# A 256-token two-block transformer kernel: parameter loads moved later, the second silu moved behind the key decays, zero products at the router, the last rows scaled and turned before their root

## The edit

- GpSimd issues its parameter loads only after the first k slab has arrived.
- ScalarE evicts the first slab of g, then computes the context key decays and the first direction's decays, then the second slab of g (two more table loads), then the rest; VectorE multiplies the first direction's decays before it copies the turned keys.
- TensorE runs four products with an all-zero operand (128x512 each), added into the four banks of the expert sum: two between the ranking matmuls, two behind them.
- For the last 128 tokens of the last layer, TensorE turns x to token order before the up projection's summed part (ScalarE copies it to xtok). At the end VectorE multiplies the down result by its gain feature by feature, TensorE turns that while the squares are summed with a one-column product per 128 features, and one operation on each half of the features applies the root and adds xtok. The last store is in two halves.

```diff
-            by_token("krc", (e1, e2), "krc_ready")
+            by_token("krc", (e1, e2), 1)
...
+            def add_nothing(banks):
+
+                for z in banks:
+                    mm(PS[:, z, :], ytok[:, 0:P], ytok[:, 0:512], start=False, stop=True, skip_group_check=True)
+
             pe.wait_ge(S("chosen"), 1)
             mm(PS[:, b, 0:32], C("before"), m32[0][:, 0], start=True, stop=False, skip_group_check=True)
             for o in (32, 64):
                 mm(PS[:, b, o:o + 32], C("ones"), m32[0][:, 0], start=False, stop=False, skip_group_check=True)
+            add_nothing((0, 1))
             pe.wait_ge(S("chosen"), 2)
             mm(PS[:, b, 64:96], C("ones"), m32[0][:, 1], start=False, stop=False, skip_group_check=True)
             mm(PS[:, b, 32:64], C("before"), m32[0][:, 1], start=False, stop=True, skip_group_check=True).then_inc(psum_full, 1)
+            add_nothing((2, 3))
...
+                if l + 1 == LAYERS:
+                    pe.wait_ge(S("x_new"), due("x_new", 4))
+                    for g in range(2):
+                        turn(("xt", g), [xT[:, 4 * g + k, th(1)] for k in range(4)])
...
-            tail_sums[0]()
-            for g in range(2):
-                out_turned(1, g, ph3.bank(pe, ("xo", 1, g)))
+
+            b_ft = [ph3.hold(pe, ("ft", g)) for g in range(2)]
+
+            def scaled_turned(ks):
+
+                pe.wait_ge(S("f_scaled"), ks[-1] // 2 + 1)
+                for k in ks:
+                    last = nc.tensor.transpose(PS[:, b_ft[k // 4], th(k % 4)], fT[:, k, th(1)], C("ident"))
+                return last
+
+            def token_sums(ks):
+
+                pe.wait_ge(S("sq_f"), due("sq_f", 9 + ks[-1] // 2))
+                for k in ks:
+                    last = mm(PS[:, bt1, 0:1], fsq[:, k, th(1)], C("one"), start=(k == 0), stop=(k == KT - 1))
+                return last
+
+            scaled_turned(range(4)).then_inc(S("f_turned"), 1)
+            token_sums(range(6))
+            scaled_turned(range(4, 6))
+            token_sums(range(6, KT)).then_inc(psum_full, 1)
+            scaled_turned(range(6, KT)).then_inc(S("f_turned"), 1)
...
+            sp.wait_ge(S("out_copied"), 2)
+            sp.dma_start(out_T[0:P, :], outt[:, 0, :]).then_inc(out_done, 16)
+            for g in range(2):
+                sp.wait_ge(S("out_copied"), 3 + g)
+                sp.dma_start(out_T[P:2 * P, 512 * g:512 * (g + 1)], outt[:, 1, 512 * g:512 * (g + 1)]).then_inc(out_done, 16)
+            sp.wait_ge(out_done, 48)
...
+            silu_of_g(0)
             inv = 1.0 / GATE_NORM
             log_exp_table()
-
             for d, e in ((0, e1), (1, e2)):
                 act.wait_ge(S("krc_arg"), d + 1)
-                A(e, e, ACT.Exp, scale=inv).then_inc(S("krc_exp"), 1)
+                A(e, e, ACT.Exp, scale=inv).then_inc(S("key_decays"), 1)
+            act.wait_ge(S("decays"), 1)
+            A(dec, lastx, ACT.Exp, scale=inv).then_inc(S("dec_ready"), 1)
+            decays_of(0)
+            nc.scalar.preload_act_table_set("silu_and_others")
+            silu_of_g(1)
+            log_exp_table()
+            act.wait_ge(S("krx_arg"), 1)
+            A(e1, e1, ACT.Exp, scale=inv).then_inc(S("key_decays"), 1)
+            act.wait_ge(S("cumb_ready"), 1)
+            decays_of(1)
+            A(e2, e2, ACT.Exp, scale=inv).then_inc(S("key_decays"), 1)
...
+            b = ph3.read(act, ("end_sums", 1))
+            link(A(rcol, PS[:, b, 0:1], ACT.Ln, scale=1.0 / D, bias=C("eps")))
+            A(rcol, rcol, ACT.Exp, scale=-0.5).then_inc(S("rs_ready"), 1)
...
+            for g in range(4):
+                if g == 3:
+                    b = ph3.read(dve, ("xo", 0, 0))
+                    V.tensor_copy(outt[:, 0, 0:512], PS[:, b, :]).then_inc(S("out_copied"), 1)
+                dve.wait_ge(S("sq_f"), due("sq_f", 9 + g))
+                b = ph3.place(("down", g))
+                for k in (2 * g, 2 * g + 1):
+                    ins = V.tensor_scalar(fT[:, k, th(1)], down_second(k), cl("g_ffn_post_2", k), None, ALU.mult)
+                ins.then_inc(psum_free[b], 1)
+                ph3.freed(dve, ("down", g))
+                dve.sem_inc(S("f_scaled"), 1)
...
+            dve.wait_ge(S("rs_ready"), due("rs_ready", 6))
+            for g in range(2):
+                dve.wait_ge(S("f_turned"), g + 1)
+                V.scalar_tensor_tensor(outt[:, 1, 512 * g:512 * (g + 1)], PS[:, ph3.place(("ft", g)), :], rcol,
+                                       xtok[:, 512 * g:512 * (g + 1)], ALU.mult, ALU.add).then_inc(S("out_copied"), 1)
...
             pool.wait_ge(S("zeroed"), 2)
+            pool.wait_ge(wl[where1[("k", 0)]], 32 + 16)
             for dst, src in PARAMS[N_FIRST:]:
                 pool.dma_start(dst, src).then_inc(params_in, 16)
```

More of the change, by code:

```diff
@@ L463, in build @@
         rsf = E3.take(T)
+        xtok = A3.view[:, 20480:20480 + D]
+        rcol = m8k[:, 0, 0:1]
         assert A2.at <= 20480
@@ L698, in _, with by_token @@
             project("g", 1, "g", hx)
-            def by_token(name, src, waits):
+            def by_token(name, src, count):
                 for d in range(2):
-                    pe.wait_ge(S(waits), d + 1)
+                    pe.wait_ge(S("keys_decayed"), count + d)
                     for t in range(TT):
@@ L721, in _ @@
                          lambda t, h=2 * hp + i: vtok[:, t, h * 256:(h + 1) * 256]) for i in range(2)], TT)
-            by_token("krx", (e1, e2), "krx_ready")
+            by_token("krx", (e1, e2), 3)
             pe.wait_ge(S("qdki_ready"), 4)
@@ L838, in _ @@
             h2_sums(ph2.bank(pe, ("ms2", 1)), 1)
-            pe.wait_ge(S("moe_zeroed"), 1)
+            pe.wait_ge(S("zeroed"), 3)
             pe.wait_ge(S("mod_added"), 3)
@@ L1451, in _ @@
                     last_unit3[where3[("down", j)]] = ("down", 3)
-                count = due("part_sums", 13 if l + 1 < LAYERS else 11)
+                count = due("part_sums", 13)
                 tail_sums = [lambda n=n, b=bt1, c=count + 2 * n: half_sums(b, n, 1, c) for n in range(2)]
-            tail_sums[0]()
-            for g in range(2):
-                out_turned(1, g, ph3.bank(pe, ("xo", 1, g)))
+            b_ft = [ph3.hold(pe, ("ft", g)) for g in range(2)]
[14 more added lines that the diff above has]
+            scaled_turned(range(6, KT)).then_inc(S("f_turned"), 1)
         @block.sync
@@ L1624, in _, with silu_of_g @@
                   scale=float((GDK // GH) ** -0.5)).then_inc(psum_free[b], 1)
-            for j in range(2):
+            def silu_of_g(j):
                 for g in range(2):
@@ L1629, in _, with decays_of @@
                       ACT.Silu).then_inc(psum_free[b], 1)
+            def decays_of(d):
+                A(qd[:, d], cum[:, d, :, T:2 * T], ACT.Exp, scale=inv).then_inc(S("qdki_exp"), 1)
+                A(ki[:, d], cum[:, d, :, T:2 * T], ACT.Exp, scale=-inv).then_inc(S("qdki_exp"), 1)
+            silu_of_g(0)
             inv = 1.0 / GATE_NORM
@@ L1639, in _ @@
                   ACT.Copy).then_inc(psum_free[b], 1)
[L1641 to L1650, removed]
             for d in range(2):
@@ L1916, in gelu @@
                     A(gcv[:, j % 2, 0:2, :], gcv[:, j % 2, 0:2, :], ACT.Gelu_apprx_tanh).then_inc(S("gelu_ready"), 1)
+                if l + 1 == LAYERS:
+                    for g in range(2):
+                        b = ph3.read(act, ("xt", g))
+                        A(xtok[:, 512 * g:512 * (g + 1)], PS[:, b, :], ACT.Copy).then_inc(psum_free[b], 1)
                 two = lambda b: PS[:, b, 0:T].rearrange("p (i c) -> p i c", i=2)
@@ L1940, in _ @@
                     half_root("end_sums", 1, 0, 3)
-                else:
-                    b = ph3.read(act, ("xo", 0, 1))
-                    A(outt[:, 0, 512:1024], PS[:, b, :], ACT.Copy).then_inc(S("out_copied"), 1)
                 for g in range(4):
+                    if g == 3 and l + 1 == LAYERS:
+                        b = ph3.read(act, ("xo", 0, 1))
+                        A(outt[:, 0, 512:1024], PS[:, b, :], ACT.Copy).then_inc(psum_free[b], 1)
+                        ph3.freed(act, ("xo", 0, 1))
+                        act.sem_inc(S("out_copied"), 1)
                     squares_of_down(g, 1)
-                half_root("end_sums", 0, 1, 0, l + 1 == LAYERS)
                 if l + 1 < LAYERS:
+                    half_root("end_sums", 0, 1)
                     squares_of_x(7, 1)
                     half_root("end_sums", 1, 1, 4)
-                else:
-                    b = ph3.read(act, ("xo", 1, 1))
-                    A(outt[:, 1, 512:1024], PS[:, b, :], ACT.Copy).then_inc(S("out_copied"), 1)
+            b = ph3.read(act, ("end_sums", 1))
+            link(A(rcol, PS[:, b, 0:1], ACT.Ln, scale=1.0 / D, bias=C("eps")))
+            A(rcol, rcol, ACT.Exp, scale=-0.5).then_inc(S("rs_ready"), 1)
         @block.vector
@@ L2040, in _, with decayed @@
             for d, e in ((0, e1), (1, e2)):
```

(34 more changed lines are left out.)

## The computation

```python
def _gla_final_state(k, v, log_a):                      # for the context, both directions
    cum = jnp.cumsum(log_a, axis=2)
    k_rem = k.astype(jnp.float32) * jnp.exp(cum[:, :, -1:, :] - cum)
    return jnp.einsum('bhtd,bhtv->bhdv', k_rem, v.astype(jnp.float32))
...
    q_dec = qc * jnp.exp(cum)                           # _gla_chunked, for the tokens
    k_inv = kc * jnp.exp(-cum)
    k_rem = kc * jnp.exp(last - cum)
...
    y_gla = jnp.matmul(o * jax.nn.silu(g), w_gla_br)    # _mixer_out
...
    for e in range(N_EXPERTS):                          # _hier_moe: group top 1, then top 2 in it
        hid = jax.nn.silu(jnp.matmul(t, w1[e])) * jnp.matmul(t, w3[e])
        out = out + combine[:, e:e + 1] * jnp.matmul(hid, w2[e])
...
    for l in range(DEPTH_2):                            # second_block
        h = rmsnorm(x, g_mix_pre[l])
...
        x = x + rmsnorm(mix, g_mix_post[l])
        h = rmsnorm(x, g_ffn_pre[l])
        x = x + rmsnorm(conv_geglu_ffn(h, ffn_w_up[l], ffn_conv[l], ffn_w_down[l]), g_ffn_post[l])
    return x
```

## Where the time went without the edit

| | |
|---|---|
| profiled execution: time / span | 1790.34 us / 1788.3 us |
| TensorE (PE) busy | 1718.6 us, 96% of the span |
| VectorE (DVE), ScalarE (ACT), GpSimd (POOL) busy | 735.7, 316.0, 180.6 us |
| granted TensorE clock, whole span | 0.989 |
| GpSimd's software queue q0 | 1216 packets, 0.89 MB, 0.2% of 16 engines' span |
| DMA rate, first two slices of 44.7 us | 343 and 277 GB/s |
| DMA rate, slices 11 to 19 (expert stage), but one | 427 to 428 GB/s |
| GpSimd issues parameter loads | from 2.51 us to 21.26 us after the start |
| first matmul of the projection k | starts at 42.36 us |
| transposes that wait for all parameter loads | start at 71.98 us |
| L845, four zero products of 128x512 at full clock | 3.60 us |

### Profiler output for the unedited kernel

The page is one execution under the profiler, slowest core; times in us unless marked ns, Lnnn a source line. Parts: engine busy times, 40 slices in busy tenths (PEclk is TensorE's granted clock), DMA queues, the critical chain, the costliest instruction groups (busy, mean ns, idle before and its releaser), DMA issues.

```text
span 1788.3 us, 25334 instructions
## 1 busy us (share of the span) xinstructions
PE 1718.6 (96%) x10888; PEld 1327.3 (74%) x10888; DVE 735.7 (41%) x1394; ACT 316.0 (18%) x524; POOL 180.6 (10%) x130
## 2 busy tenths in 40 slices
PE   5999999999999999999999999999999999999997
PEld 2436788884545454545598989999899898999987
DVE  3006333141111111111259544698146844469913
ACT  2003212021000000000114222111011422211101
POOL 4000000000000000000101210452000121044200
PEclk9999999998999999999999999999999999999999
DMA  9772412565999999999642122445433212244540
GB/s 343 277 274 103 138 51 95 179 248 237 428 428 428 427 427 427 428 427 428 251 142 95 48 95 95 139 147 187 165 114 141 95 48 95 95 140 146 186 165 24
DMA packets 116714, 375.79 MB, mean 210 GB/s; under 512 B 12715, under 2 KB 62227, under 8 KB 101137
## 3 DMA queue, kind: packets, MB, share of 16 engines
q1 hardware_dynamic: 115236, 373.54, 54.4%
q0 software_dynamic: 1216, 0.89, 0.2%
q10 hardware_dynamic: 172, 0.05, 0.0%
HBM read 373.41 MB, written 1.05 MB: 209 GB/s over the span
## 4 chain that ended last, share of the span: by engine, by line
PE 74%; DMA 17%; DVE 7%; ACT 1%; issue 1%; SPq 0%; DVEq 0%
PE PS L581 25%; DMA ring<-in_moe_w_dram 15%; PE PS L1348 13%; PE PS L894 8%; PE PS L1402 6%; PE PS L1316 3%; PE PS L1291 3%; PE PS L1423 2%; PE PS L925 2%; PE PS L802 2%; PE PS L1006 1%; DMA ring<-in_w_in_dram 1%; DVE arena L2356 1%; PE PS L867 1%; PE PS L616 1%
## 5 line engine op out<-in xcount | busy, mean ns | idle before, releaser
L581 PE MATMUL PS<-arena,ring 128*128 128x256 f32 (+1 forms) x1344 | 312.4, 393 | 2.7 <-DMA ring<-in_w_in_dram 1.7
L581 PEld LDWEIGHTS PS<-arena,ring 128*128 128x128 f32 x1344 | 254.9, 191 | 55.1 <-issue 17.9
L894 PE MATMUL PS<-ring,arena 128*64 128x512 f32 x1024 | 225.1, 593 | 7.8 <-DMA ring<-in_moe_w_dram 6.8
L1348 PE MATMUL PS<-arena,ring 128*128 128x128 f32 x2016 | 226.1, 275 | 0.0
L1348 PEld LDWEIGHTS PS<-arena,ring 128*128 128x128 f32 x2016 | 225.9, 192 | 0.2
L894 PEld LDWEIGHTS PS<-ring,arena 128*64 128x64 f32 x1024 | 74.2, 137 | 155.5 <-issue 155.5
L925 PE MATMUL PS<-ring,arena 128*64 128x512 f32 x512 | 113.4, 595 | 0.5 <-ACT arena L1730 0.5
L1402 PE MATMUL PS<-arena,ring 128*128 128x256 f32 x512 | 111.5, 379 | 0.0
L1402 PEld LDWEIGHTS PS<-arena,ring 128*128 128x128 f32 x512 | 96.8, 190 | 12.9
L2274 DVE TENSOR_TENSOR arena<-arena,PS 128x512 f32<-128x512 f32 x16 | 16.9, 1054 | 215.0 <-PE PS L894 215.0
L581 PE MATMUL PS<-arena 128*128 128x128 f32 (+3 forms) x704 | 87.4, 282 | 6.8 <-DVE arena L2567 3.3
(11 more groups left out here) (394 smaller groups left out, 1976.9 us busy)
## 6 DMA issues: line engine op xcount, KB each, us to landing
ring<-in_moe_w_dram SPq DMA_DIRECT2D x96, 2048.0 KB, 16.5
ring<-in_w_in_dram SPq DMA_DIRECT2D x23, 2048.0 KB, 8.0
ring<-in_ffn_w_up_dram SPq DMA_DIRECT2D x44, 1024.0 KB, 7.5
ring<-in_w_mod_dram SPq DMA_DIRECT2D x24, 1024.0 KB, 9.8
ring<-in_ffn_w_down_dram SPq DMA_DIRECT2D x10, 2048.0 KB, 7.9
ring<-in_w_out_dram SPq DMA_DIRECT2D x4, 2048.0 KB, 8.0
ring<-in_w_gla_br_dram SPq DMA_DIRECT2D x2, 2048.0 KB, 7.6
ring<-in_w_o_dram SPq DMA_DIRECT2D x2, 2048.0 KB, 8.4
```

The lines of the kernel that those rows point to most:

```text
L581: last = mm(PS[:, b, place] if not isinstance(place, tuple) else PS[place[0], b, place[1]], lhsT(k), rhs(k), start=(k == 0), stop=(k == K ...
L894: last = mm(PS[e * SLOTS:(e + 1) * SLOTS, 4 + j, :], hg[:, k, e * SLOTS:(e + 1) * SLOTS], expert_slab(2 * j + e, KT)[:, k, :], start=(k == ...
L1348: last = mm(PS[:, b, th(i)], w4[:, k, th(i)], b4[:, k, :], start=(first and i == 0 and k == 0), stop=(end and i == 1 and k == 3), skip_gro ...
```

## Measured

Run time went down by 1.0%.

The changed kernel takes 1770.70 us (median of 4 runs, 1767.60 to 1775.22) against 1789.62 us for the kernel before: ratio 0.9895, 95% interval 0.9881 to 0.9908. That is 18.9 us faster; the range ended at 1772.0 us, so the forecast was too small a gain. The profiled execution is the fastest of the four (1767.60 us, span 1765.8 us), so its trace shows 22.5 us of gain and the median 18.9.

What follows compares the result with a forecast made beforehand. TensorE, busy 96% of the span, was taken to set the time except at the start, in the expert stage (weight stream) and at few waits. Four gains summed to 13.4 us, giving 1776.0; forecast 1776.3 us, range 1772.0 to 1781.5.

Steps and rivals of the forecast that it cites:

- Start: Projection k's wait for modulation weights: issuing 0.89 MB of parameters later, at 343 GB/s, gains 2.6 us.
- Key decays: Waits for context keys (4.4 us) and token keys (0.7 us) go, exponentials no longer behind second silu: gain 5 us.
- Router: From 402 to 412 us, zero products hold the clock and expert weights start earlier: gain 3.3 us, fairly likely.
- End: After the last down matmul, the turn overlaps the root: 5.5 us for 8.9, less 1 for x transposes; gain 2.5.
- The rival: Parameters land at about 90 us, not 62; TensorE stands 18 us before transposes: about 1794 us; chance of slower 0.03.

Runs made afterwards that it cites:

- second trace of the changed kernel: The changed kernel run once more with no edit: 1772.87 us, ratio to the kernel before 0.9903; its profiled execution has a span of 1770.5 us.

## Review

### Why the prediction was wrong

The direction was right; the sizes of three terms of the sum were too small, the start's above all, and one term is not seen in the medians. The kernel was forecast 13.4 us faster by the sum and measured 18.9 us faster by the medians (22.5 between the two profiled executions).

- **Start: 2.6 us forecast, 6.8 us in the trace.** This is the largest miss, and the step that failed is the price of the parameter loads, "0.89 MB at 343 GB/s". With nothing changed but the moment of these loads, the kernel went from 1789.12 to 1783.47 us, and the end of the projection k came 6.4 us earlier. The loads are small in bytes, but their packets held all 16 DMA engines for 4.1 us (5.5% of 75 us), twice what their bytes take at the 421 GB/s of the undisturbed stream. And the packets of the weight stream beside them ran slower, 325 GB/s from 24 to 36 us. By 36 us the stream was 2.61 MB behind, 6.2 us at 421 GB/s. A part of the price was in the page before: 0.2% of 16 engines' span of 1788.3 us is about 3.6 us (2.7 to 4.5 with the rounding). The slower stream beside them was not. The Trainium skill's page "DMA: Bandwidth & Descriptors" (Specifications) asks for 512 B or more in a transfer for full rate; the trace agrees in kind: 832 of the 1216 parameter packets are under 512 B, they carry 13 KB, and before the change they held the 16 engines for 1.5 us, where 13 KB at 421 GB/s is 0.03 us. Size alone does not give the price: putting one load of 0.13 MB, 48 packets, back to the start cost it 0.4 us, and putting 0.52 MB of other weights back cost it 2.5 us, twice their bytes. That leaves 3.6 us by subtraction to the other 26 loads, the largest of 44 KB, of which 1.4 us are seen from 12 to 16 us (279 GB/s in place of 422); why the large packets slow down beside them stays open.
- **Key decays: 5 us forecast, 8.2 us in the trace.** The two waits, 4.4 and 0.7 us, were counted, but not the clock. After the 4.4 us of idling the granted clock was 0.83 from 190 to 210 us, and the 16 turned context keys took 3.68 us where they take 1.91 at full clock, the products behind them 14.75 in place of 13.98. With this part alone the first score product came 8.4 us earlier and the kernel went from 1790.16 to 1783.41 us. The router term had priced the clock; the same price was owed here.
- **Router: 3.3 us forecast, 3.3 us in the traces of the stage, none seen in the medians.** From the first rank matmul to the first expert product it is 10.5 us with the zero products and 13.8 us before. With them taken out of the changed kernel, the stage's trace is back at 13.8 us, yet the median is 1770.03 us, not above the changed kernel's 1770.70 and 1772.87 us; with intervals 5 to 6 us wide these medians neither show the 3.3 us nor exclude them. And the profiled execution of the changed kernel loses 1.65 us just ahead: the older zero products took 5.25 us in place of 3.60, at half clock, after the same 1.70 us wait that did not drop the clock in the kernel before. That step of the forecast, that what the stage gains the kernel gains, is neither shown nor refuted.
- **End: 2.5 us forecast (8.9 less 5.5 less 1 is 2.4), 4.0 us in the trace** (5.0 less the 1.04 us that the eight transposes of x take). From the last down matmul to the last operation it was 4.5 us, not 5.5, and the half-sized last store ended 0.6 us sooner, which the forecast did not count. From the end of the last down matmul to the end of the span it is 6.9 to 7.0 us in all five traces with the new end and 12.0 us in all three with the old one. The mechanism was as forecast: the turn no longer stands behind the root. Its last products end at 1761.43 us, before the root's last operation does (1761.69).
- **The rival, parameter loads landing so late that TensorE stands,** did not come: GpSimd issued them from 36.45 to 55.19 us, and the transposes behind them started at 65.21 us with at most 0.42 us of wait (in the second trace of the changed kernel). It was closer than forecast: the sum had them landed by about 62 us, ahead of transposes at 72 us. The last of them took 10 us from issue to landing, so they landed at about 65 us, just as the transposes, by then 6.8 us earlier, were due.

The four terms as the traces have them, with the router's 3.3 us less the 1.65 us just ahead of it, are 6.8 + 8.2 + 1.65 + 4.0 = 20.7 us. The rest of the 22.5 is chiefly one stretch near 1400 us, here before and then after the change:

```profile
1400.23 5.41 PE L581 MATMUL PS<-arena,cst 128*128 128x256 f32 x16 [2.44 <-ACT arena L1810]
```

```profile
1383.57 3.72 PE L583 MATMUL PS<-arena,cst 128*128 128x256 f32 x16 [2.44 <-ACT arena L1853]
```

The wait is the same, but before the change the clock fell behind it (0.83) and after it did not. That is luck of an execution: the group took 5.41 us in six of the eight traces, three variants of the changed kernel among them, and 3.72 us in the two of the unaltered changed kernel. The second profiled execution of the changed kernel is 4.7 us longer than the first, chiefly for a wait of 3.4 us on VectorE in a feed-forward that the diff doesn't touch.

So the main cause of the measured 18.9 us is the start and the key decays together: each alone in the kernel before, they took 5.65 and 6.75 us off the medians, 12.4 us in all. The end, read from the traces and not tried alone, adds 4.0. The remaining 2.5 us are not assigned; they are less than the spread of the runs. What broke the range, which ended at 1772.0 us, is the start above all: with its 4.2 us more, the sum of 1776.0 would have been 1771.8 us, already just outside. The key decays' 3.2 us more alone would have left it inside, at 1772.8 us.

### What to carry to other kernels

Price small loads at least by the share of the DMA engines that their packets take, not by their bytes (here 4.1 us against 2.1, and the whole price was 6.4), and keep them out of a stretch in which the stream of weights sets the time. Price a wait of TensorE with what the clock takes behind it: here a 4.4 us wait cost about 7 us (4.4, and 1.8 and 0.8 more for the two groups of products behind it). A stage's gain in a trace is not yet shown as a gain of the kernel, and medians can't show it where its size is that of the runs' spread; there it takes more runs, or the stage's time in several traces.

### What the runs showed that was not expected

- The same short wait drops the clock in one execution and not in the next. After a 1.70 us wait of the router's second half the four older zero products took 3.60 us in three traces (the kernel before, the kernel before with late loads alone, the second of the changed kernel) and 4.98 to 5.30 us in the five others.
- GpSimd slows VectorE when both add in SBUF: an addition of 128x1024 took VectorE 1.22 us alone and 3.38 us beside GpSimd's. The Trainium skill's page "SBUF — State Buffer" (Who interferes with whom) has it that a VectorE instruction with two SBUF inputs contends with a GpSimd instruction that reads SBUF; the trace agrees, 3.38 against 1.22 us. What it costs hangs on the moment: in two traces GpSimd's addition started in the middle of the four operations ahead of the one TensorE waits for, these took 5.85 and 5.84 us in place of 1.79, and TensorE waited 3.4 us. This is one source of the spread of the changed kernel's eight runs (1767.6 to 1775.2 us); how much of it is not shown.
- DMA engines that are busy all the time (share 1.01 and 1.02) moved 327 GB/s in one case and 395 in the other, and 279 against 422 in another stretch. The busy share does not say whether a stream is at its rate.
